# GpSimd taken out of the seams between layers: VectorE scales the branch and adds the squares itself, and the squares of the two FFNs move to the second group

### Which function is being tuned?

```python
def rms_norm(x, g):
    y = xf * lax.rsqrt(jnp.mean(xf * xf, axis=-1, keepdims=True) + RMS_EPS)
    return y * g

for i in range(DEPTH):                      # DEPTH = 2: convolution, then mLSTM
    h = rms_norm(x, norm_mix_pre[i])
    mix = conv_mixer(h, ...) if i == 0 else mlstm_mixer(h, ...)
    x = x + rms_norm(mix, norm_mix_post[i])
    f = swiglu_ffn(rms_norm(x, norm_ffn_pre[i]), w_gate[i], w_up[i], w_down[i])
    x = x + rms_norm(f, norm_ffn_post[i])
```

### What was edited?

GpSimd keeps only the sum for the very first projection. At the seams `scale_pair` and `sum_prep` go; VectorE multiplies pair j + 1 by `rp` while it handles pair j (pairs 0 and 1 at the start). The squares are added by VectorE in pairs into a 2 x 320 tile `acc2`, and TensorE sums its two halves with two accumulating matmuls. For `qkv` this is done during group 0, one pair behind. For the two FFNs ScalarE's squares and VectorE's adds are moved to group 1, two pairs in each of its first four windows; the sum over features stands ahead of unit 5 of group 1, and the reading of group 0's PSUM moves from windows 0, 1 and 2 of group 1 to windows 4, 5 and 6. GpSimd's load of `C0` and a few memsets start at the first pair of `qkv` and no longer after its sum.

```diff
-            def scale_pair(name, j):          # GpSimd: branch *= rp
-            def sum_prep(name, k_clear):      # GpSimd: accA += sq, one chunk at a time
-            pool.wait_ge(ln_step, 1)
-            sum_prep("up0a", 2)
-            sum_prep("qkv", 3)
+            pool.wait_ge(prep_front, C // 2 * prep_no["qkv"] + 1)
...
-            sum_prep("up1a", 4)
...
-            pool.wait_ge(stat_inv, POST_K[-1])
-            for j in range(1, C // 2):
-                scale_pair("end", j)
...
# ScalarE
+            def prep_square(name, j):
+                if name != "pw1":
+                    act.wait_ge(prep_front, C // 2 * prep_no[name] + j + 1)
+                if j >= 2:
+                    if name == "pw1":
+                        act.wait_ge(prep_sum, 2 * j - 2)
+                    else:
+                        act.wait_ge(pair_sum, C // 2 * (sq_preps.index(name) - 1) + j - 1)
+                s.activation(sq[:, j % 2, :, :], x[:, 2 * j:2 * j + 2, :], ACT.Square).then_inc(prep_sq, 1)
...
-                    if k >= 2:
-                        act.wait_ge(prep_sum, 2 * k - 2)
-                    s.activation(sq[:, j % 2, :, :], x[:, 2 * j:2 * j + 2, :], ACT.Square).then_inc(prep_sq, 1)
+                    if name in ("pw1", "qkv"):
+                        prep_square(name, j)
...
+                        before = {j: [lambda j=j: prep_square(f"up{l}a", 2 * j), lambda j=j: prep_square(f"up{l}a", 2 * j + 1)]
+                                  for j in range(C // 4)}
+                        before[C // 4] = [lambda: stat_rx(k_stat + 1, a.group0)]
+                        before[C // 4 + 1] = [lambda: up_first_half(up_first[a.name])]
+                        before[C // 4 + 2] = [lambda: up_second_half(up_first[a.name], 0)]
+                        window(a, 1, split, before)
# VectorE
-                    if j == 0:
-                        v.tensor_tensor(branch[:, two, :], branch[:, two, :], wide(rp), ALU.mult).then_inc(prep_scaled, 1)
-                        dve.wait_ge(prep_scaled, k + 1)
-                    else:
-                        dve.wait_ge(pair_scaled, k * (C // 2 - 1) + j)
+                    for n in ((0, 1) if j == 0 else (j + 1,) if j + 1 < C // 2 else ()):
+                        pair = slice(2 * n, 2 * n + 2)
+                        v.tensor_tensor(branch[:, pair, :], branch[:, pair, :], wide(rp), ALU.mult).then_inc(prep_scaled, 1)
+                    dve.wait_ge(prep_scaled, C // 2 * k + j + 1)
...
+            def pair_add(name, j):
+                k = C // 2 * (sq_preps.index(name) - 1) + j
+                dve.wait_ge(prep_sq, k + C // 2 + 1)
+                if j == 0:
+                    v.tensor_copy(acc2[:, :, :], sq[:, 0, :, :]).then_inc(pair_sum, 1)
+                else:
+                    dve.wait_ge(pair_sum, k)
+                    v.tensor_tensor(acc2[:, :, :], acc2[:, :, :], sq[:, j % 2, :, :], ALU.add).then_inc(pair_sum, 1)
...
+                if name == "qkv":
+                    for j in range(n):
+                        out.setdefault(j + 1, []).append(lambda j=j: pair_add(name, j))
...
+                        before = {j: [lambda j=j: pair_add(f"up{l}a", 2 * j), lambda j=j: pair_add(f"up{l}a", 2 * j + 1)]
+                                  for j in range(C // 4)}
+                        before[C // 4] = [lambda: inverse(k_inv + 1, rx), lambda: up_part1(a, 0)]
+                        before[C // 4 + 1] = [lambda: up_part2(a.group0, up_first[a.name])]
+                        before[C // 4 + 2] = [lambda: up_part3(up_first[a.name], 0)]
+                        window(a, 1, split, before)
# TensorE
+                    pe.wait_ge(pair_sum, C // 2 * sq_preps.index(name))
+                    for i in range(2):
+                        sum_over_features(PS[:, b, T:512], acc2[:, i, 0:cut], start=i == 0, stop=i == 1)
+                    for i in range(2):
+                        last = sum_over_features(PS[:, b + 1, T:2 * T - cut], acc2[:, i, cut:T], start=i == 0, stop=i == 1)
+                    last.then_inc(stat_sum, 1)
...
-                phase(a, prep_windows(f"up{l}a", [lambda: stat_rx(f"up{l}a", a.group0)]))
+                group(a, 0, prep_windows(f"up{l}a"))
+                group(a, 1, {C // 4 + 1: [lambda: stat_rx(f"up{l}a", a.group0)]})
+                with pe.Fori(2, a.groups) as g:
+                    group(a, g)
```

More of the change, by code:

```diff
@@ L151, in trunk_kernel @@
         accB = sb("accB", [P, T])
+        acc2 = sb("acc2", [P, 2, T], place=[at[0] - 2 * T * 4])
         tA = sb("tA", [P, 2, T])
@@ L254, in trunk_kernel @@
         x_turned, cache_turned, cache_ready = sem("x_turned"), sem("cache_turned"), sem("cache_ready")
-        prep_scaled, pair_scaled, prep_front, prep_act = sem("prep_scaled"), sem("pair_scaled"), sem("prep_front"), sem("prep_act")
+        prep_scaled, prep_front, prep_act = sem("prep_scaled"), sem("prep_front"), sem("prep_act")
         prep_sq, prep_hi, prep_lo, prep_sum = sem("prep_sq"), sem("prep_hi"), sem("prep_lo"), sem("prep_sum")
+        pair_sum = sem("pair_sum")
         stat_sum, stat_root, stat_inv, ln_step = sem("stat_sum"), sem("stat_root"), sem("stat_inv"), sem("ln_step")
@@ L388, in _ @@
             pool.dma_start(conv_sample[0, :, 0:TAIL - L, :], cache_conv[0, :, L:TAIL, :]).then_inc(stored, 16)
[L390 to L394, removed]
-            def scale_pair(name, j):
[L398 to L401, removed]
-            def sum_prep(name, k_clear):
[L405 to L423, removed]
+            g.memset(accA[:, :], 0.0).then_inc(sums_clear, 1)
+            pool.wait_ge(sums_clear, 1)
+            for j in range(C // 2):
+                pool.wait_ge(prep_sq, j + 1)
+                for i in range(2):
+                    if i or j:
+                        pool.wait_ge(prep_sum, 2 * j + i)
+                    g.tensor_tensor(accA[:, :], accA[:, :], sq[:, j % 2, i, :], ALU.add).then_inc(prep_sum, 1)
             g.memset(w_if[:, :, :], 0.0).then_inc(w_if_ready, 1)
@@ L653, in prep @@
                     act.wait_ge(prep_front, q + 1)
-                    k = C // 2 * sq_preps.index(name) + j
                     for c in (2 * j, 2 * j + 1):
@@ L742, in ffn @@
                 a, da, b, db = (ph[f"{n}{l}{s_}"] for s_ in "ab" for n in ("up", "down"))
-                before = preps(f"up{l}a", [lambda: stat_rx(k_stat + 1, a.group0)])
+                before = preps(f"up{l}a")
                 bank = BANKS * ((a.group0 - 1) % 2)
@@ L755, in ffn @@
                         window(b, 0, split, {0: [lambda: plain_out(da, da.groups - 1, da.group0 + da.groups - 1)]})
-                    with act.Fori(1, up.groups - 1) as w:
+                    else:
[5 more added lines that the diff above has]
+                        window(a, 1, split, before)
+                    with act.Fori(1 if up is b else 2, up.groups - 1) as w:
                         window(up, w, split, up_window(w))
@@ L1063, in squares_window, with looped @@
                 return {0: [lambda: add_squares(p, w - 1)]}
-            def looped(p, make):
-                with dve.Fori(1, p.groups - 1) as w:
+            def looped(p, make, start=1):
+                with dve.Fori(start, p.groups - 1) as w:
                     done[0] = w * p.units + (p.unit0 + AHEAD - UNSPLIT)
@@ L1078, in ffn @@
                 window(a, 0, split, preps(f"up{l}a", first=[lambda: add_squares(prev, prev.groups - 1),
-                                                           lambda: inverse(k_inv, rp)],
-                                          then=[lambda: inverse(k_inv + 1, rx)]))
+                                                           lambda: inverse(k_inv, rp)]))
                 for up, down in ((a, da), (b, db)):
@@ L1090, in ffn @@
                         window(b, 0, split, {})
-                    looped(up, up_window)
+                        looped(up, up_window)
+                    else:
+                        before = {j: [lambda j=j: pair_add(f"up{l}a", 2 * j), lambda j=j: pair_add(f"up{l}a", 2 * j + 1)]
+                                  for j in range(C // 4)}
+                        e0 = up_first[a.name]
+                        done[0] = None
+                        before[C // 4] = [lambda: inverse(k_inv + 1, rx), lambda: up_part1(a, 0)]
+                        before[C // 4 + 1] = [lambda: up_part2(a.group0, up_first[a.name])]
+                        before[C // 4 + 2] = [lambda: up_part3(up_first[a.name], 0)]
+                        window(a, 1, split, before)
+                        looped(up, up_window, 2)
                     last = up_window(up.groups)
@@ L1345, in stat_rx @@
                 cut = 512 - T
-                pe.wait_ge(prep_sum, C * (sq_preps.index(name) + 1))
-                sum_over_features(PS[:, b, T:512], accA[:, 0:cut], start=True, stop=True)
-                sum_over_features(PS[:, b + 1, T:2 * T - cut], accA[:, cut:T], start=True, stop=True).then_inc(stat_sum, 1)
+                if name == "pw1":
```

(10 more changed lines are left out.)

### What did one profiled run look like?

How to read it: one execution, slowest core, us unless ns; L and a number is a source line. 1 busy time by engine, 2 the same in 40 slices (tenths; PEclk the granted TensorE clock), 3 DMA queues, 4 the chain that set the end, 5 groups by cost and what they waited for, 6 DMA issues and landing times.

```text
span 3162.9 us, 50861 instructions
## 1 busy us (share of the span) xinstructions
PE 2938.4 (93%) x18482; PEld 2777.5 (88%) x18482; DVE 1638.8 (52%) x2025; ACT 1046.7 (33%) x1232; POOL 456.7 (14%) x728
## 2 busy tenths in 40 slices
PE   7998349799999999999799999998999999999997
PEld 4775249799999999999688888997999999999997
DVE  1999974744443344444755445356544433444445
ACT  2000133443333333333423323344433333333332
POOL 2888840300000000000400000003000000000001
PEclk9999679899999999999899999998999999999998
DMA  5332114344444444444334343443444444444442
GB/s 155 122 125 94 60 63 146 100 149 149 147 152 148 151 147 150 149 152 148 93 102 149 104 153 130 153 135 111 140 147 152 146 153 147 152 147 150 149 150 83
DMA packets 370463, 423.23 MB, mean 134 GB/s; under 512 B 27034, under 2 KB 298114, under 8 KB 370018
## 3 DMA queue, kind: packets, MB, share of 16 engines
q1 hardware_dynamic: 363680, 399.61, 39.5%
q0 software_dynamic: 5744, 22.21, 2.3%
q10 hardware_dynamic: 960, 0.38, 0.1%
HBM read 409.22 MB, written 14.31 MB: 134 GB/s over the span
## 4 chain that ended last, share of the span: by engine, by line
PE 80%; DVE 9%; POOL 6%; issue 2%; ACT 1%; DMA 1%; ACTq 0%; POOLq 0%; DVEq 0%; SPq 0%
PE PS L1301 25%; PE PS L1303 24%; PE PS L1302 24%; POOL y_pair L480 3%; POOL prod L477 3%; DVE branch L949 2%; DVE x L976 2%; DVE lo L854 2%; PE PS L1299 1%; DVE xl L998 1%; PE PS L1500 1%; PE PS L1517 1%; PE PS L1494 0%; DMA vrows<-in_mlstm_g_norm 0%; DMA x_rows<-in_x_sample 0%
## 5 line engine op out<-in xcount | busy, mean ns | idle before, releaser
L854 DVE TENSOR_TENSOR lo<-raw,hi 128x1024 fp32r<-128x1024 f32 x688 | 854.9, 1243 | 1152.8 <-ACT hi L589 1152.7
L1301 PE MATMUL PS<-xh,hi 128*128 128x320 f32 x4096 | 1282.0, 313 | 79.2 <-issue 41.3
L1302 PE MATMUL PS<-xl,hi 128*128 128x320 f32 x4096 | 1273.6, 311 | 0.0
L1303 PE MATMUL PS<-xh,lo 128*128 128x320 f32 x4096 | 1273.6, 311 | 0.0
L589 ACT ACTIVATE hi<-raw 128x1024 fp32r<-128x1024 f32 x688 | 724.4, 1057 | 1185.4 <-PE PS L1303 1185.0
L1301 PEld LDWEIGHTS PS<-xh,hi 128*128 128x128 f32 x4096 | 776.9, 190 | 98.1 <-issue 52.3
L1302 PEld LDWEIGHTS PS<-xl,hi 128*128 128x128 f32 x4096 | 776.8, 190 | 0.0
L1303 PEld LDWEIGHTS PS<-xh,lo 128*128 128x128 f32 x4096 | 776.1, 189 | 0.0
L1303 PE MATMUL PS<-hh,lo 128*128 128x320 f32 x1408 | 435.1, 309 | 0.0
L1301 PE MATMUL PS<-hh,hi 128*128 128x320 f32 x1408 | 435.1, 309 | 0.0
L1302 PE MATMUL PS<-hl,hi 128*128 128x320 f32 x1408 | 435.1, 309 | 0.0
(11 more groups left out here) (261 smaller groups left out, 1359.8 us busy)
## 6 DMA issues: line engine op xcount, KB each, us to landing
raw<-in_ffn_w_gate SPq DMA_DIRECT2D x352, 256.0 KB, 2.9
raw<-in_ffn_w_up SPq DMA_DIRECT2D x352, 256.0 KB, 3.1
raw<-in_ffn_w_down SPq DMA_DIRECT2D x352, 256.0 KB, 3.0
raw<-in_conv_w_pw SPq DMA_DIRECT2D x192, 256.0 KB, 2.9
raw<-in_mlstm_w_v SPq DMA_DIRECT2D x64, 256.0 KB, 3.0
raw<-in_mlstm_w_out SPq DMA_DIRECT2D x64, 256.0 KB, 2.9
raw<-in_mlstm_w_q SPq DMA_DIRECT2D x64, 128.0 KB, 2.3
raw<-in_mlstm_w_k SPq DMA_DIRECT2D x64, 128.0 KB, 2.3
```

The costliest lines, as they stand in the source:

```text
L854: v.tensor_tensor(lo[:, slot, :, :], raw[:, slot, :, :], hi[:, slot, :, :].bitcast(F32), ALU.subtract).then_inc(lo_done, 1)
L1301: mm(out, hi[:, slot, kk, cols], rhs_hi[:, k, :], start=begin, stop=False, skip_group_check=True)
L1302: mm(out, hi[:, slot, kk, cols], rhs_lo[:, k, :], start=False, stop=False, skip_group_check=True)
L1303: ins = mm(out, lo[:, slot, kk, cols], rhs_hi[:, k, :], start=False, stop=end, skip_group_check=True)
```

### How fast was the old version?

| | |
|---|---|
| measured, median of 3 | 3166.46 us |
| profiled execution | span 3162.9 us |
| PE busy | 2938.4 us (93%) |
| DVE busy | 1638.8 us (52%) |
| ACT busy | 1046.7 us (33%) |
| POOL busy | 456.7 us (14%) |
| seam up0a: end of `rp` / first matmul / sum over `accA` | 562.9 / 569.43 / 611.32 us |
| seam up0a, 570 to 600: DVE busy | 30.0 of 30.0 us |
| seam up0a, 570 to 610: PE busy, granted clock by 5 us | 32.0 us; 0.50, 0.96, 1.00, 1.00, 1.00, 0.93, 0.73, 1.00 |
| seam up0a: TensorE waiting for `xl` (six waits) | 8.0 us |
| seam up1a: end of `rp` / last `xl` | 2181.7 / 2226.6 us |
| seam up0a: last `xl` | 607.8 us |
| seam qkv: start of the gate matmuls (L1455) in successive units | 1532.48, 1537.39, 1542.30, ..., 1559.61, 1564.53, 1569.44 us |
| steady stretch 625 to 640: PE | 104 matmuls in 15.00 us |

### What was predicted before the run?

VectorE, stretched by GpSimd, was taken to set the pace in the FFN seams. Two FFN seams 20 us, qkv 1.5 and end 2.5 sum to 24 us: 3166.5 - 24 = 3142.5 us, range 3136 to 3151.

### Did it help?

The edit saved 1.1% of the run time.

The changed kernel takes 3129.22 us (median of 4 runs, 3128.46 to 3133.55) against 3167.27 us (4 runs, 3166.4 to 3168.1): 38 us less, ratio 0.9885 with a 95% interval of 0.9874 to 0.9897.

The account below looks back on a forecast made before the run.

Parts of the forecast that it names:

- main mechanism: FFN seams: VectorE sets the pace, stretched by GpSimd; taking over GpSimd's work should cost VectorE less than the contention does.
- The window and the first start: FFN seams: a VectorE window of about 3.8 us without GpSimd, and the first xl 1.5 us earlier.
- The second fall of the clock: FFN seams, group 0: no second clock dip was expected, within some 32.5 us for the group.
- The first group and the second: FFN seams: group 0 in some 32.5 us, not 41.9, giving about 11 us, less 1 in group 1.
- The last seam: End of the kernel: multiplication plus adds fall from 17.1 to 14.3 us, 2.5 us gained, all on the path.
- The seam into the mLSTM (qkv): qkv seam: units already follow at TensorE's own 4.9 us, so only the earlier start is gained, 1.5 us.
- tight point: FFN seams, group 1: reciprocal, PSUM reads and split follow the late sum; 1 us taken off each seam's gain.

### Why was the prediction wrong in size and right in its main mechanism?

**The main cause.** The kernel got faster because GpSimd no longer works beside VectorE in the seams. With every change kept and GpSimd only made busy again with additions that nothing waits for, the kernel took 3155.7 us and not 3131.4, and both FFN stretches were back at 957.0 and 956.3 us (957.4 and 956.8 before the change, 946.2 and 944.2 after it). The prediction had said that VectorE sets the pace in the FFN seams, that its instructions are stretched by GpSimd, and that taking over GpSimd's work costs it less than the stretching. That held: 28 multiplications and 24 adds came over at 41 us, and VectorE's other work in the seams fell by 62 us. The Trainium skill, "SBUF — State Buffer", section "SBUF: two separate sides", says that the port pair shared by VectorE and GpSimd "is an exclusive lock, not a bandwidth split", held for a whole instruction, and names VectorE instructions with two inputs in SBUF against a GpSimd operation that reads SBUF as one such case. The traces agree in that what starts first is not slowed: a split that had started 0.16 us ahead of GpSimd's additions kept its 1.21 us, and the xl behind it took 1.90 us and not 1.01. How long the lock is held was not measured.

**The window and the first start: right.** Forecast were 3.8 us per window of VectorE, about 3.7 us per unit of TensorE, and a first xl 1.5 us earlier. The trace shows windows of 3.76 us and a first xl 1.8 us earlier (it ended 4.6 us after the reciprocal's end and not 6.4). TensorE's own unit is 3.5 us, and in the middle of the seam its units started 3.76 us apart, so that VectorE still set the pace, by 0.25 us a unit; before, six waits for xl came to 8.0 us. The second fall of the clock in the seam, to 0.57 of full speed at 599 to 603 before, is gone, as forecast; what it cost by itself was not separated from the waits.

**The first group and the second: two terms mis-sized.** The first group was forecast at 32.5 us, with 6.4 for its first unit. It took about 31.5 us in the first FFN seam and 31 in the second (counted back from the sum, five units of 3.5 us), the first unit 5.7 us in the first of them. In the second group the prediction took 1 us off each seam for a wait behind the sum of squares, which now comes late. That wait did not exist: TensorE was busy without a gap from 595 to 627 us. The chain from the sum's first matmul at 616.5 to the end of the next split at 623.4 took 6.9 us, and TensorE had two units to work on meanwhile. Only the sum itself cost 0.5 us more, with eight matmuls for four. The FFN stretches gained 11.2 and 12.6 us where 10 each stood in the sum: 3.8 us too little for both.

**The last seam: half of what it gave.** The forecast was 2.5 us and the measured gain 5.0, in every trace. Of the 2.5 us missing, 0.3 were rounded off (17.1 less 14.3 is 2.8). 0.9 is arithmetic: a multiplication followed at once by the next instruction occupies 0.73 us from start to start and not its recorded 0.82, so that a pair takes 1.66 us and eight 13.4, not 14.3. The last 1.3 us had no term: behind VectorE's last addition stand transposes and output copies. With x coming sooner and evenly, all but the last transposes are done beside the additions, and those run at a granted clock of 1.00 (12 in 1.53 us), where before 36 stood in one queue of 5.8 us at 0.69 to 0.85, so that the tail shrank from 7.3 to 6.0 us.

**The seam into the mLSTM (qkv): a wait left out, and the clock moved.** The forecast was 1.5 us, from the earlier start. Two traces show 1.9 and one 5.3. From its reciprocal up to the last gate matmuls the seam gained more, 4.5 us (they ended 15.9 us earlier than before, and its reciprocal had started 11.4 earlier), 1.8 of it by the earlier start. TensorE had still waited 2.4 us for xl there before. So a wait stood in a seam that the prediction held to run at TensorE's own pace. In two of three executions 2.4 us of it went again before the first mLSTM head, in a stretch where the granted clock was 0.55, that is, mostly at the 1.2 GHz level of the two, and in the third it did not fall there, which was worth 3.2 us over the same matmuls.

**The sum.** 23.8 (FFNs) + 1.9 or 5.3 (qkv) + 5.0 (end) is 31 to 34 us, where the prediction had 24. The medians differ by 38.0 us in the first comparison and by 33.5 in a second one, in which the kernel before ranged from 3158.7 to 3168.1 us by itself. Against the first pair of traces 7 us of the 38 are missing: the traced execution of the changed kernel was 4.3 us above its median, that of the kernel before 2.9 below. What makes such executions differ was shown only for 3.2 us at the mLSTM's start; the rest stays open. The range ended at 3136 for a sum whose terms were rounded down twice (2.8 to 2.5 and 1.6 to 1.5) and had no share for what one execution differs from the next.

**Was the second group needed?** With the squares added by VectorE in group 0 again, the kernel took 3141.0 us: 9.6 us of the gain depend on it, and in the traces 6.3 us of the FFN stretches. With only the multiplication moved to VectorE, and GpSimd still adding squares, it took 3148.6 us against 3164.9. Both parts of GpSimd's work had their price: 5.6 us in each FFN seam for the multiplications, another 5.6 to 6.9 for the squares, of which, by difference, about half is contention and half the place of the adds.

### What carries over to other kernels?

Where VectorE sets the pace, work given to GpSimd beside it is not free, though nothing waits for it: compare the mean of one VectorE instruction where GpSimd is busy and where it is idle, and if they differ (here 1147 against 545 ns), count the work as if VectorE did part of it. Then price a back-to-back chain by the distance of its starts and not by recorded durations, follow the last seam to the very end of the span, look at the distance of successive units even where no wait is listed, and do not subtract for a tight point unless its chain, in rows, is longer than the work queued ahead of it. The same rows of a second trace tell which stretches repeat within 0.2 us and which depend on where the clock falls.

### What did the runs show that was not expected?

GpSimd's cost to VectorE depends on what starts first: 4.75 us of GpSimd additions per window cost VectorE 1.88 us (5.64 against 3.76), 2.5 us cost it 1.3 (5.06 against 3.76), and splits that had begun before were untouched (1.21 us), while one that met a running GpSimd multiplication took 2.58. The way from the reciprocal `rx` of qkv to the first mLSTM head's large matmuls takes 25.2 to 28.7 us with the same instructions: 25.2 in the kernel with GpSimd made busy in the FFN seams, 28.6 in two executions and 25.4 in a third of the changed kernel itself, 28.7 with only the multiplication moved. What decides where TensorE's clock falls there stays open.
